# A transformer layer pair in one core: the opening's order of loads, norm steps, power tables and u

## What was changed

The first chunk is loaded and split in two halves (blocks 0 to 3, then 4 to 7), with the first rows of x between them. The idle warm-up matmuls go from 9 to 24 (each runs as two passes). The sine and cosine of the state-space angles move behind the second rows of x, a fourth chunk is prepared inside the loop over x, and the total and spread of the norm come one step later on TensorE (after k = 5 and 6 instead of 4 and 5). GpSimd takes the root before it builds the power tables. Chunks 6 and 7 are prepared between the normed operands, ahead of the rotary angles. u leaves PSUM raw, copied by ScalarE, and GpSimd multiplies it with the factor in place, after the first power table. The first score waits four blocks longer.

```diff
@@ -240,7 +240,9 @@
                 n = count[0]
                 count[0] += 1
                 c = n // CB
-                if n % CB == 0:
+                if n == 0:
+                    e.wait_ge(*at("lo_a"))
+                elif n % CB == 0 or n == 4:
                     e.wait_ge(*lo_at(c))
                 blocks[n:n + 1] = [(name, k, m[1] if type(m) is tuple else m)]
                 first.setdefault((name, m), n)
@@ -297,7 +299,7 @@
 
 
             e.wait_ge(*at("ones"))
-            for _ in range(9):
+            for _ in range(24):
                 e.matmul(B[7][:, 0:128], ones[:, :], ones[:, :], start=True, stop=True)
 
 
@@ -305,9 +307,9 @@
                 e.wait_ge(*at("oplo", "xg", k))
                 for j in range(4):
                     proj("in", 36 + j, B[4 + j], XG, [k])
-                if k == 4:
+                if k == 5:
                     total("n1", 59, B[2])
-                if k == 5:
+                if k == 6:
                     spread("n1", 60, B[3])
 
 
@@ -430,7 +432,7 @@
                         continue
                     e.wait_ge(*free_a(s - 2))
                     proj("in", m, B[s % 2], N1, range(4))
-                    if att and part == 0:
+                    if att and part == 0 and b:
                         score(b, 0)
                     if att and part == 1 and b % 3 == 0:
                         score(b, 1)
@@ -439,12 +441,14 @@
                         turn(B[3], PR[1], 4, "ptr1", b)
                     proj("in", m, B[s % 2], N1, range(4, 8))
                     if part == 0:
+                        if b == 0:
+                            score(0, 0)
                         if att:
                             e.wait_ge(*at("v_sb", b))
                             if b:
                                 e.wait_ge(*at("pt0", b - 1))
                             else:
-                                e.wait_ge(*at("u", 3))
+                                e.wait_ge(*at("u_raw", 3))
                             turn(B[4], VT[b % 2], 4, "vtr", b)
                     if part == 1 and phase == 0:
                         ssm_turn(j)
@@ -803,32 +807,47 @@
 
             e.wait_ge(*at("small"))
             e.activation(F(PP)[:, 0:16], col("ldt", 0, 16), ACT.Exp).then_inc(*sig("dt"))
-            prep(-2 * CB)
+            e.wait_ge(*at("sp0", "w"))
+            e.activation(whi[:, 0:512], raw[:, 0:512], ACT.Copy).then_inc(*sig("hi_a"))
             for k in range(9):
                 if k < 8:
                     e.wait_ge(*at("io%d" % k, 0))
                     e.activation(R(XG[k][0]), F(X_RAW[k]), ACT.Copy, scale=col("g_mix", k)).then_inc(*sig("ophi", "xg", k))
-                if k == 1:
+                if k == 0:
+                    e.wait_ge(*at("w0", 0))
+                    e.activation(whi[:, 512:W], raw[:, 512:W], ACT.Copy).then_inc(*sig("hi", 0))
+                    ready[0] = 1
+                if k == 3:
                     e.wait_ge(*at("ang", 0))
                     e.activation(F(PP)[:, 80:96], F(PP)[:, 48:64], ACT.Sin).then_inc(*sig("sin", 0))
                     e.wait_ge(*at("ang", 1))
                     e.activation(F(PP)[:, 96:112], F(PP)[:, 64:80], ACT.Sin).then_inc(*sig("cos", 0))
-                if k in (2, 4):
+                if k in (2, 4, 6):
                     prep(4 * k - 2 * CB)
                 if k:
                     square("n1", k - 1, F(X_RAW[k - 1]), 59, (60, 61))
-            prep(CB)
+            prep(3 * CB)
 
             def halves(name, n, w, ops):
                 for k in range(n):
                     e.wait_ge(*at("w", name, k))
                     e.activation(R(ops[k][0]), F(w[k % len(w)]), ACT.Copy).then_inc(*sig("ophi", name, k))
-                    if name == "n1" and k in (1, 5):
-                        prep((k // 4 + 2) * CB)
+                    if name == "n1":
+                        if k in (1, 3, 4, 6):
+                            u_raw((0, 0, None, 1, 2, None, 3)[k])
+                        elif k in (2, 5):
+                            prep((k // 3 + 4) * CB)
+
+            def u_raw(j):
+                e.wait_ge(*made("in", 36 + j))
+                e.activation(F(U[j]).rearrange("p (r c) -> p c r", r=4), B[4 + j].rearrange("p (c r) -> p c r", r=4),
+                             ACT.Copy).then_inc(*sig("u_raw", j))
 
             halves("n1", 8, (62, 63, 65), N1)
-            e.activation(F(RBS), B[3], ACT.Copy).then_inc(*sig("rb_sb"))
-            prep(4 * CB)
+            e.wait_ge(*at("oplo", "n1", 7))
+            e.activation(F(RBS).rearrange("p (r c) -> p c r", r=4), B[3].rearrange("p (c r) -> p c r", r=4),
+                         ACT.Copy).then_inc(*sig("rb_sb"))
+            prep(first.get(("in", 24), 0))
             e.wait_ge(*at("ang1", 0))
             e.activation(F(RS1), F(43), ACT.Sin).then_inc(*sig("sin", 1))
             e.wait_ge(*at("ang1", 1))
@@ -1348,7 +1367,7 @@
                 e.wait_ge(*at("ophi", name, k))
                 e.tensor_tensor(R(lo), src, R(hi).bitcast(F32), SUB).then_inc(*sig("oplo", name, k))
 
-            def scaled(name, n, src, g, rb, w, ops):
+            def scaled(name, n, src, g, rb, w, ops, ahead=()):
                 e.wait_ge(*at("rb", name))
                 for k in range(n + 1):
                     if 3 <= k < n:
@@ -1358,8 +1377,8 @@
                                                op1=MUL).then_inc(*sig("w", name, k))
                     if k:
                         low(name, k - 1, F(w[(k - 1) % len(w)]), *ops[k - 1])
-                    if name == "n1" and k in (2, 6):
-                        prep((k // 4 + 2) * CB)
+                    if k in ahead:
+                        prep((ahead.index(k) + 4) * CB)
 
             def modulated(name, rb, w, ops, so, sh):
                 for k in range(9):
@@ -1392,45 +1411,43 @@
             dt, x_, e_, ang, tmp, sn, cs, mag, bre, bim, nr, den, zre, zim, u1, u2, _, _, nxt_r, nxt_i, mag4 = pv[:21]
             lam = [F(HIGH)[:, 256 + 80 * c:336 + 80 * c].rearrange("p (n i) -> p n i", n=5) for c in range(2)]
             are, aim = col("are", 0, 16), col("aim", 0, 16)
-            e.wait_ge(*at("dt"))
-            then(e.tensor_tensor(ang, aim, dt, MUL))
-            sincos("ang", ang, tmp)
-
-
-            prep(-2 * CB)
+
+
+            e.wait_ge(*at("hi_a"))
+            e.tensor_tensor(wlo[:, 0:512], raw[:, 0:512], whi[:, 0:512].bitcast(F32), SUB).then_inc(*sig("lo_a"))
             for k in range(8):
                 hi, lo = XG[k]
                 e.wait_ge(*at("ophi", "xg", k))
                 e.scalar_tensor_tensor(out=R(lo), in0=F(X_RAW[k]), scalar=col("g_mix", k), in1=R(hi).bitcast(F32), op0=MUL,
                                        op1=SUB).then_inc(*sig("oplo", "xg", k))
-                if k in (2, 4):
+                if k == 0:
+                    e.wait_ge(*at("hi", 0))
+                    e.tensor_tensor(wlo[:, 512:W], raw[:, 512:W], whi[:, 512:W].bitcast(F32), SUB).then_inc(*sig("lov", 0))
+                    ready[0] = 1
+                if k == 1:
+                    e.wait_ge(*at("dt"))
+                    then(e.tensor_tensor(ang, aim, dt, MUL))
+                    sincos("ang", ang, tmp)
+                if k in (2, 4, 6):
                     prep(4 * k - 2 * CB)
                 if k >= 2:
                     add_up("n1", k - 1, 59, (60, 61))
             add_up("n1", 7, 59, (60, 61))
-            prep(CB)
+            prep(2 * CB)
             variance("n1", B[2], 1024, ST_1)
-            e.wait_ge(*at("ident"))
-            diagonal("n1", ST_1, 60)
-            scaled("n1", 8, X_RAW, lambda k: col("g_mix", k), B[3], (62, 63, 65), N1)
 
             e.wait_ge(*at("pos1"))
             then(e.tensor_copy(F(RS1), F(43).bitcast(I32)))
             then(e.tensor_scalar(F(43), F(RS1), col("if1"), None, MUL))
+            e.wait_ge(*at("ident"))
+            diagonal("n1", ST_1, 60)
+            prep(3 * CB)
+            scaled("n1", 8, X_RAW, lambda k: col("g_mix", k), B[3], (62, 63, 65), N1, (3, 6))
             sincos("ang1", F(43), F(44))
             e.wait_ge(*at("cst"))
             e.tensor_copy(identb[:, :], F(64)[:, 0:128])
             e.tensor_copy(maskb[:, :], F(64)[:, 128:512]).then_inc(*sig("masks"))
 
-            def u_out(j):
-                e.wait_ge(*made("in", 36 + j))
-                if j == 0:
-                    e.wait_ge(*at("rb_sb"))
-                e.tensor_tensor(F(U[j]).rearrange("p (r c) -> p c r", r=4), B[4 + j].rearrange("p (c r) -> p c r", r=4),
-                                F(RBS).rearrange("p (c r) -> p c r", r=4), MUL).then_inc(*sig("u", j))
-
-            u_out(0)
-            u_out(1)
             start_of("in", 24)
             e.wait_ge(*at("sin", 1))
             e.wait_ge(*at("cos", 1))
@@ -1648,8 +1665,6 @@
                     start_of("in", 24 + m0)
                     rope(a)
                     if a == 0:
-                        u_out(2)
-                        u_out(3)
```

(23 more changed lines are left out.)

## The computation

```python
y = x * rsqrt(mean(x*x, axis=-1) + EPS) * g_mix        # x: 512 tokens x 1024, f32
proj = y @ w_in                                         # 3*1536 (q, k, v) + 512 (u) + 2*1024 (gates)
q, k = partial_rotary(q, positions), partial_rotary(k, positions)
attn = dilated_band_attention(q, k, v)                  # 12 heads, dilations 1, 4, 16
ssm = complex_state_space(u, a, exp(log_dt), b, c)      # needs powers of the step exp(dt * a)
# gated merge, w_out, residual; gated feed-forward; a second block of the same size; final norm
```

## Baseline

| what | value |
|---|---|
| median of three runs | 1911.83 us |
| the profiled execution's own time | 1913.66 us |
| its span | 1911.9 us |
| TensorE (PE) busy | 1861.2 us (97%) |
| VectorE (DVE) / ScalarE (ACT) / GpSimd (POOL) busy | 55% / 39% / 14% |
| first projection matmul starts | 8.86 us |
| start of one projection matmul to the next, at full and at half clock | 0.23 / 0.43 us |
| first matmul of block 56 starts | 59.37 us |
| last matmul of block 63 ends | about 67.7 us |
| GpSimd takes the root | 32.96 to 33.99 us |
| normed operands: first product starts, last low part ends | 36.94 / 49.83 us |

### Its profile

The page is one execution under the profiler, slowest core; times in us unless marked ns, Lnnn a source line. Parts: engine busy times, 40 slices in busy tenths (PEclk is TensorE's granted clock), DMA queues, the critical chain, the costliest instruction groups (busy, mean ns, idle before and its releaser), DMA issues.

```text
span 1911.9 us, 21206 instructions
## 1 busy us (share of the span) xinstructions
PE 1861.2 (97%) x8294; PEld 1464.9 (77%) x8294; DVE 1058.5 (55%) x1576; ACT 749.8 (39%) x1187; POOL 260.8 (14%) x354
## 2 busy tenths in 40 slices
PE   7899999999999999999999999899999999999998
PEld 6788888877877888888887777656567788888886
DVE  5755554564656545554468594455555465435543
ACT  4454445542344222222443653344444244324431
POOL 7075445200000000000001140211100000000000
PEclk8999999999999999999999999999999999999999
DMA  4322222234334545552323223312114223332321
GB/s 171 111 75 88 70 83 86 67 88 148 95 129 163 178 164 182 193 187 88 127 67 113 85 66 105 126 34 72 35 32 160 88 77 91 97 99 88 99 77 67
DMA packets 64259, 199.44 MB, mean 104 GB/s; under 512 B 7136, under 2 KB 11488, under 8 KB 64160
## 3 DMA queue, kind: packets, MB, share of 16 engines
q1 hardware_dynamic: 64160, 198.09, 32.2%
HBM read 189.68 MB, written 8.39 MB: 104 GB/s over the span
## 4 chain that ended last, share of the span: by engine, by line
PE 66%; issue 20%; DVE 8%; ACT 3%; POOL 1%; DMA 0%; POOLq 0%; DVEq 0%; SPq 0%; ACTq 0%
PE bank L249 19%; PE bank L251 18%; PE bank L250 18%; PE bank L628 2%; PE bank L654 2%; DVE wlo L1322 1%; PE bank L641 1%; PE bank L536 1%; ACT whi L791 1%; DVE tile L1856 1%; DVE tiler L1349 1%; PE bank L295 1%; PE bank L338 1%; PE bank L354 1%; DVE tile L1357 0%
## 5 line engine op out<-in xcount | busy, mean ns | idle before, releaser
L249 PE MATMUL bank<-tiler,whi 128*128 128x512 f32 x2272 | 922.2, 406 | 18.9 <-DVE wlo L1322 7.1
L251 PE MATMUL bank<-tiler,wlo 128*128 128x512 f32 x2272 | 900.5, 396 | 0.0
L250 PE MATMUL bank<-tiler,whi 128*128 128x512 f32 x2272 | 900.3, 396 | 0.0
L791 ACT ACTIVATE whi<-raw 128x1024 fp32r<-128x1024 f32 x286 | 301.0, 1054 | 642.9 <-PE bank L251 635.9
L249 PEld LDWEIGHTS bank<-tiler,whi 128*128 128x128 f32 x2272 | 431.2, 190 | 138.5 <-issue 31.2
L251 PEld LDWEIGHTS bank<-tiler,wlo 128*128 128x128 f32 x2272 | 430.4, 189 | 101.1
L250 PEld LDWEIGHTS bank<-tiler,whi 128*128 128x128 f32 x2272 | 431.4, 190 | 96.4 <-issue 3.4
L1322 DVE TENSOR_TENSOR wlo<-raw,whi 128x1024 fp32r<-128x1024 f32 x267 | 331.1, 1246 | 295.5 <-ACT whi L791 295.1
L2094 POOL TENSOR_TENSOR stat<-stat,scl 128x4 f32<-128x4 f32 x7 | 7.1, 1012 | 1114.7 <-DVE stat L1340 681.7
L2033 DVE SCALAR_TENSOR_TENSOR tile<-bank,sm,tile 128x511 f32<-128x511 f32 x44 | 33.0, 750 | 96.9 <-ACT tile L1296 62.0
L2085 POOL TENSOR_TENSOR wlo<-raw,whi 128x1024 fp32r<-128x1024 f32 x19 | 45.6, 2398 | 256.0 <-ACT whi L791 256.0
(11 more groups left out here) (357 smaller groups left out, 1615.6 us busy)
## 6 DMA issues: line engine op xcount, KB each, us to landing
raw<-wst SPq DMA_DIRECT2D x286, 512.0 KB, 3.6
wide<-wadaT SPq DMA_DIRECT2D x48, 512.0 KB, 3.5
tile<-xT SPq DMA_DIRECT2D x16, 256.0 KB, 5.7
spare<-tile SPq DMA_DIRECT2D x16, 256.0 KB, 2.0
tile<-spare SPq DMA_DIRECT2D x16, 256.0 KB, 5.6
out<-tile SPq DMA_DIRECT2D x8, 256.0 KB, 2.0
tile<-gblk SPq DMA_DIRECT2D x5, 256.0 KB, 4.6
us<-tile SPq DMA_DIRECT2D x4, 256.0 KB, 2.0
```

Of the source, the lines that this page charges most:

```text
L249: e.matmul(bank, whi[:, o:o + 128], hi, start=start, stop=False)
L250: e.matmul(bank, whi[:, o:o + 128], lo, start=False, stop=False)
L251: e.matmul(bank, wlo[:, o:o + 128], hi, start=False, stop=stop).then_inc(*sig("blk", n))
L791: e.activation(whi[:, c % NHL * W:(c % NHL + 1) * W], raw[:, c % NRAW * W:(c % NRAW + 1) * W], ACT.Copy).then_inc(*sig("hi", c))
```

## Expected

TensorE, busy 97% of the span, bounds the kernel. Opening terms of at most 17.8 us shrink to 12.4 because normed operands pace TensorE; 0.4 comes off for the later first score: 1899.8 us, range 1896.5 to 1903.5.

## Timing with the edit

Change in run time: -0.29%.

The changed kernel takes 1906.49 us (median of 13 runs, 1903.82 to 1909.97) against 1912.29 us for the kernel before beside it (13 runs, 1907.66 to 1914.19). The ratio is 0.9971, 95% interval 0.9962 to 0.9979. The forecast was 1899.8 us, range 1896.5 to 1903.5.

A forecast was written before the change was run, and what follows sets the result against it.

The forecast's parts named there:

- a wait of 5.7 us: Opening, TensorE waiting for the diagonal: the root behind the variance hides entirely under k = 6 and 7, gaining 5.7 us.
- the 5.1 us wait before v's first block: Opening, TensorE waiting for chunk 7's low part from VectorE: 5.1 us go, as chunks 6 and 7 precede the angles.
- The opening's sum of 12.4 us: Normed operands end near 43 us and pace TensorE; block 63 ends at 55.3 instead of 67.7: 12.4 of at most 17.8.
- The clock's term: Half clock after the waits: 14 matmuls regain 0.2 us each, 2.8; those after the first wait regain about 1.5.
- The start: First projections: warm-up lasts to about 8.5 us, projections start near 8.6 at full clock; gain 2.4 us, with 0.3 of start.
- the opening's gain: After the opening: u, decay and rope move about as early, second power table has slack; 0.4 off for later first score.
- The prediction's way to a slower kernel: GpSimd holds u past 75 us, SyncE's queue stands, late chunks idle TensorE at half clock: 1916 us; slower 0.02.

## Review

### Why the direction was right and the size wrong

**The main cause of the gain was named.** The prediction said that the norm's root, moved ahead of GpSimd's power table, ends a wait of 5.7 us. It does, and it moves all of VectorE's later work up. With the root moved alone in the kernel before, the time was 1904.96 us against 1912.32, 7.4 us faster. The whole change measures less, 5.8 us (1906.49 against 1912.29; the intervals of the two ratios overlap). So the root's place is the main cause of the gain, and the rest of the change added nothing that the medians show.

**The step that failed first: the 5.1 us wait before v's first block "goes".** The profile named VectorE's low part of a chunk of weights as its releaser, and the prediction removed that. That block, block 48, needs a second thing, a free PSUM bank, and so ScalarE's copy of head 0's q out of it. In the kernel before that copy ended at 57.5 us, only 1.7 us ahead of the named chunk. It stands in ScalarE's program behind sines that wait for VectorE's rotary angles. In the changed kernel, with the chunk moved, the wait was 4.6 us and named after the copy. With the copy moved ahead of the sines too, it was 0.5 us, and the kernel was 12.8 us ahead at 338 us instead of 9.7.

**The opening's sum of 12.4 us held a miscount that other errors nearly cancelled.** The prediction let TensorE finish blocks 32 to 47 at 44 us and block 63 at 55.3. That is sixteen blocks, 48 matmuls at full clock. It set this against 67.7 us before, which was the end of block 55: the block behind the 5.1 us wait was block 48 and not 56. By the same working block 55 would have ended at 49.7 us, 18 us earlier. The traces give less. Blocks 32 to 47 ended at 46.3 us in the changed kernel instead of 44. With q copied first block 55 then started 15.7 us ahead, and a new wait of 3.4 us for the exponentials of the first score, which the prediction did not have, left 12.8 us. That 12.8 lies near the forecast 12.4 is luck.

**The clock's term followed the wait.** The prediction took back 2.8 us for 14 half-clock matmuls. As the wait stayed, 9 of them stayed: about 1 us came back. The kernel before with only the named chunk prepared earlier shows the term by itself: block 48 starts 0.4 us earlier, the wait before it is 3.5 instead of 5.1 us, the granted clock stays at 1.00, and the kernel gains 2.9 us (1909.40 against 1912.32).

**The start gained nothing.** The prediction gave 0.3 us for an earlier start and 2.4 for full clock in the first projections. The 48 warm-up passes took 8.34 us, 5.8 in a microsecond and not 7, and ended at 9.38 instead of about 8.5 us, so the first projection started at 9.14 instead of 8.86. The clock was at 1.00 as forecast, and the fifth projection block started 2.1 us earlier. But the norm's total and spread had moved one step later on TensorE, and the first product of the normed operands started at 30.68 us, against 29.80 with the root moved alone. Blocks 32 to 47, which follow these products, ended at 46.3 us, against 46.5 with the root alone: of the 2.4 us, about 0.2 reached the path.

**The step that was missing: a place 1150 us later.** The prediction carried the opening's gain straight to the end. By the kernel before's time, the changed kernel's trace was 11.1 us ahead at 1222 us, 5.9 at 1232 and 6.8 from 1268 us on. There a VectorE product of 32x512 starts within 0.15 us of a GpSimd product. In the kernel before VectorE is first and takes 0.68 us; in the changed one GpSimd is first, and VectorE takes 2.81 us. TensorE then waits 2.6 instead of 0.5 us for the first score and runs 5.7 us at half clock. With GpSimd's product held behind VectorE's, the changed kernel took 1904.37 us, and its trace kept 9.3 of 9.4 us to the end. (The trace shows 4 us for this place, the medians 2.1, with overlapping intervals, so its size is less sure than its mechanism.) The same hold in the kernel before changed nothing (ratio 0.9999). The Trainium skill, page "SBUF — State Buffer", section "SBUF: two separate sides", says that a VectorE operation with two SBUF inputs and a GpSimd operation take one shared port pair in turn, whole instructions at a time. The rows agree: GpSimd still needed 2.26 of the 2.81 us, and the product ended 0.55 us after it, near its own 0.68 us.

**Together.** With q copied first and GpSimd's product held, the kernel took 1901.43 us, 10.6 us faster, inside the range that was forecast. That is 1.6 us from the forecast, but as the opening's sum was right by luck, it does not confirm the forecast's terms. The prediction's way to a slower kernel, u coming late from GpSimd and stopping the stream of chunks, did not happen: u was multiplied by 60.6 us. That multiplication does cost VectorE about 4 us ahead of the first score's maxima; that it caps any further gain in the opening is read from the trace and was not tested.

What stays open is one step behind the turned order at 1216 us. ScalarE and VectorE wait there for the same block of TensorE, 6 us earlier. VectorE starts 0.01 us behind ScalarE in the kernel before and 0.36 us behind it in the changed kernel. The same split stands in all eight traces, four kernels built on either program, so it belongs to the program and is not chance. Why VectorE takes up the block later is not known. Nor is the cause of the last 1.5 us that the changed kernel's trace loses between 1540 and 1897 us.

### What to carry to other kernels

Before a wait is crossed off, list everything that its instruction needs (data, a free bank, a free buffer) with the time each was ready. The profile names only the last, and here the next was ready only 1.7 us earlier, in another engine's program order. A copy that frees a PSUM bank belongs ahead of work that waits for a third engine. And when a kernel is shifted, look for places far away where two engines start within tenths of a microsecond of each other: there a gain can be handed back, and here one wait on the right engine kept it.

### What the runs showed of the hardware

- A VectorE product of 32x512 with both inputs in SBUF took 0.68 us when it started 0.13 us ahead of a GpSimd product of 128x1024, and 2.81 us when it started 0.09 us behind one. Operations on 16 columns took 1.2 instead of 0.17 us beside GpSimd's products of 128x512. An operation with one input was held up too: the 32x512 TENSOR_SCALAR that starts 0.02 us behind a GpSimd product at 1221.85 us of the kernel before took 2.66 us, where its twin just before took 0.42.
- After waits of TensorE of 4.6 us (clock 0.55 in the window behind), 5.1 us (0.50) and 6.6 us (0.50) the granted clock was halved to 1.2 GHz. After 3.5 us it stayed at 2.4 GHz. After 3.3 and 3.4 us of the same code it was at half in one execution, through a window of 5.5 us and with a loss of 2.2 us, and at full in the other. Shorter waits halved it too: the 2.6 us before the first score, three matmuls after a wait of 0.6 us (0.50), and in five of the eight traces the 2.5 us near 1140 us (0.50 in the 3 us behind), which left it at 1.00 in the other three. The Trainium skill, page "TensorE: Matmul & The Clock Gate", section "What's actually happening", says that the monitor's window runs free of the kernel. That the same code gets either clock is in line with it.
- A wait that the profile calls "issue" (2.6 us before the first score) was a wait for VectorE: it fell to 0.5 us when VectorE's product was no longer held up.
